# Two later attentions of a two-block transformer: transposes ahead of outputs, outputs taken one head later

**Profiler page.** One profiled execution on the slowest core, in us unless ns is written; L12 is line 12 of the kernel. 1 busy time (PEld: TensorE's weight loads), 2 busy tenths in 40 slices (PEclk: granted clock), 3 DMA queues, 4 the chain that ended last, 5 costly groups with the idle time before them and its releaser, 6 DMA issues.

```text
span 1718.3 us, 19984 instructions
## 1 busy us (share of the span) xinstructions
PE 1506.2 (88%) x7512; PEld 1114.9 (65%) x7512; DVE 1100.2 (64%) x2001; ACT 757.2 (44%) x1394; POOL 274.8 (16%) x317
## 2 busy tenths in 40 slices
PE   7999999999997777777777777778999999899999
PEld 7999989988883322222232322238788879778887
DVE  5459646765586666666666677457576556757654
ACT  5544455444443333333343343335455335755532
POOL 0000000000024333333333333322000001100000
PEclk9999999999999999999999999999999999999999
DMA  6754444453489999999999999962265653126553
GB/s 234 255 175 169 151 145 147 172 172 123 150 311 422 421 421 422 421 421 422 421 413 421 420 420 417 417 261 98 99 207 186 196 196 125 54 77 213 179 194 121
DMA packets 71040, 442.06 MB, mean 257 GB/s; under 512 B 7031, under 2 KB 9343, under 8 KB 25504
## 3 DMA queue, kind: packets, MB, share of 16 engines
q0 software_dynamic: 36864, 268.45, 37.7%
q1 hardware_dynamic: 30208, 163.59, 27.9%
q10 hardware_dynamic: 3872, 8.75, 1.5%
HBM read 439.70 MB, written 2.63 MB: 257 GB/s over the span
## 4 chain that ended last, share of the span: by engine, by line
PE 61%; DMA 25%; DVE 8%; ACT 3%; issue 2%; POOL 0%; ACTq 0%; SPq 0%; DVEq 0%; PEldq 0%; POOLq 0%
DMA arena<-experts,xn 24%; PE banks L1124 18%; PE banks L1153 18%; PE banks L1469 7%; PE banks L1184 7%; PE banks L1189 4%; DVE arena L2021 2%; DVE w_lo L1613 1%; PE banks L1279 1%; PE banks L1231 1%; PE banks L1302 1%; ACT xn L922 1%; ACT xn L926 1%; ACT xn L915 1%; PE banks L1316 0%
## 5 line engine op out<-in xcount | busy, mean ns | idle before, releaser
L1469 PE MATMUL banks<-arena,xn 128*128 128x512 f32 x1024 | 479.3, 613 | 161.4 <-ACT xn L926 161.4
L1613 DVE TENSOR_TENSOR w_lo<-raw,w_hi 128x2048 fp32r<-128x2048 f32 x154 | 352.6, 2290 | 229.9 <-PE banks L1153 109.9
L1469 PEld LDWEIGHTS banks<-arena,xn 128*128 128x128 f32 x1024 | 187.7, 192 | 450.9 <-ACT xn L926 260.1
L2021 DVE CUSTOM_DVE_ANT_0 arena<-arena,banks 128x1024 f32<-128x1024 f32 x256 | 312.2, 1219 | 213.1 <-DMA arena<-experts,xn 212.9
L637 ACT ACTIVATE w_hi<-raw 128x2048 fp32r<-128x2048 f32 x154 | 294.8, 1916 | 214.8 <-PE banks L1153 132.3
L572 POOL DMA_INDIRECT arena<-experts,xn x256 | 243.1, 949 | 433.5 <-PE banks L1469 383.6
L1124 PE MATMUL banks<-op,w_hi 128*128 128x256 f32 x2016 | 274.1, 286 | 2.3 <-ACT op L662 2.3
L1124 PEld LDWEIGHTS banks<-op,w_hi 128*128 128x128 f32 x2016 | 255.1, 192 | 6.6 <-ACT op L662 3.6
L1153 PE MATMUL banks<-w_hi,op 128*128 128x512 f32 x896 | 225.7, 391 | 6.4 <-ACT w_hi L637 3.3
L915 ACT ACTIVATE xn<-xn,stat 128x2 f32<-128x2 f32 x128 | 37.8, 295 | 394.6 <-DVE xn L2021 394.6
L1153 PEld LDWEIGHTS banks<-w_hi,op 128*128 128x128 f32 x896 | 167.9, 189 | 42.3 <-issue 8.0
(11 more groups left out here) (236 smaller groups left out, 1190.5 us busy)
## 6 DMA issues: line engine op xcount, KB each, us to landing
raw<-wstream SPq DMA_DIRECT2D x154, 1024.0 KB, 5.0
arena<-experts,xn POOLq DMA_INDIRECT x256, 13.2
xn<-mem_in ACTq DMA_DIRECT2D x2, 1024.0 KB, 5.0
scratch<-scratch ACTq DMA_DIRECT2D x1, 1536.0 KB
x<-x_in SPq DMA_DIRECT2D x2, 512.0 KB, 5.1
arena<-scratch ACTq DMA_DIRECT2D x1, 1024.0 KB, 7.2
arena<-keys_in ACTq DMA_DIRECT2D x1, 1024.0 KB, 5.0
out_dram<-x SPq DMA_DIRECT2D x4, 256.0 KB, 2.0
```

The source lines that it names most:

```text
L1469: mm = pe.matmul(sums[:, n, :], diag[:, s, :], rows[:, s, D + n * CW:D + (n + 1) * CW], start=(at == 0), stop=(at == PAIRS - 1), skip_grou ...
L1613: dve.tensor_tensor(w_lo[:, n % LO, :, :], raw[:, n % RAW, :, :], w_hi[:, n % HI, :, :].bitcast(F32), ALU.subtract).then_inc(lo_ready, 1)
L2021: dve.tensor_tensor_reduce(u, u, token_rows[k // PAIRS][:, :, :], 1.0, 0.0, ALU.mult, ALU.add, dots[:, s:s + 1]).then_inc(dot_ready, 1)
```

**Old kernel.**

| | us |
|---|---|
| time, median of 3 runs (1719.22 to 1722.07) | 1719.53 |
| the profiled execution: its time | 1720.11 |
| the profiled execution: its span | 1718.3 |
| PE busy (88% of the span) | 1506.2 |
| DVE busy (64%) | 1100.2 |
| ACT busy (44%) | 757.2 |
| `mema` with the pooling products, scores of the first head to the last take | 1182.09 to 1212.99 |
| `swa` and `memb`, scores of the third `swa` head to the start of the output projection | 1467.73 to 1513.00 |

**Computes.**

```python
def pool_mixer(u, pool_w, pool_scale):
    ...
    d = (window_sum / cnt[None, :, :, None] - uf).astype(u.dtype)
    mixed = jnp.einsum('bsgc,gcd->bsgd', d, pool_w)
    return mixed.reshape(B, S, MAIN_WIDTH) * pool_scale

def swa_sink_attention(q, k, v, sinks):
    ...
    m = jnp.maximum(jnp.max(s, axis=-1, keepdims=True), sink)
    e = jnp.exp(s - m)
    p = e / (jnp.sum(e, axis=-1, keepdims=True) + jnp.exp(sink - m))
    o = jnp.einsum('bnkgqp,bnpkd->bnqkgd', p.astype(vb.dtype), vb)
    ...

def memory_attention(q, mk, mv):
    s = jnp.einsum('bshd,bmhd->bhsm', q, mk).astype(jnp.float32) * (HEAD_DIM ** -0.5)
    p = jax.nn.softmax(s, axis=-1)
    o = jnp.einsum('bhsm,bmhd->bshd', p.astype(mv.dtype), mv)
    ...

for l in range(DEPTH_2):
    ...
    h = h + jnp.concatenate([main_out, mem_out], axis=-1) @ w_out[l]
    h = h + sq_relu_mlp(rmsnorm_2(h, norm_mlp[l]), w_up[l], w_down[l])
```

**Patch.** A tuple names the attentions in which PE transposes a head before it makes the previous head's output. `mema` and `swa` are added to it.

```diff
-TURN_FIRST = ("cross", "memb")
+TURN_FIRST = ("cross", "mema", "swa", "memb")
```

**Predicted.** DVE's late products were taken to bound the memory attention, PE and DVE to be nearly level in the window attention, the rest PE-bound. Plus 2.0 and plus 1.2 give plus 3.2 us: 1722.7 us, 8 in 10 between 1720.0 and 1725.0.

**Outcome.** Run time stayed within half a per cent, up by 0.32%.

The changed kernel takes 1725.77 us (median of 7 runs, 1725.32 to 1726.75), the kernel before, run beside it, 1720.12 us (1719.22 to 1722.07): the ratio is 1.0032, with a 95% interval of 1.0022 to 1.0042. It is slower by about 5.6 us; the forecast was 1722.7 us with a range up to 1725.0.

A forecast was written before the change was run, and what follows sets the result against it.

The forecast's parts named there:

- the loss beside the pooling: Memory attention: output 1 waits for output 0's late take, next pooling products start about 1.1 us later; plus 2.0 us in all.
- two window heads at 4.95 us: Window attention: output now follows the transposes, delaying next scores 0.65 to 0.8 us; 4.78 becomes about 4.95 us, some four pairs.
- about 1 us lost in the early heads: Window attention, early on: about 1 us lost around the weight's low part.
- the end gives something back: End of the window attention: the output of head 10 fills PE's wait for ACT's copy; gives back some, no size stated.
- the window stretch: Window attention as a whole: slower pairs and early loss, less what the end gives back; plus 1.2 us.
- The rival way to a faster kernel: Window heads: later take lets DVE normalise earlier, two heads 4.6 us; pooling hides half its loop; 1718.5 us, no own chance.

**Why the prediction was right or wrong.**

The main cause of the measured 5.6 us are two rings between PE and DVE, one in each attention, that the two parts of the change made longer. By the traces of before and after they are worth 2.1 us in the attention beside the pooling and 2.8 us in the window attention (2.2 in its steady pairs of heads, 1.4 in its early heads, less 0.7 at its end). The other 0.7 us is the granted clock, 1.7 us more in the window heads and 1.2 us less in a norm that the change does not touch, and 0.2 us ahead of the first attention.

**Right: the loss beside the pooling, 2.0 us forecast, 2.11 us measured.** The step said that an output would wait for a PSUM bank whose earlier output DVE takes only behind the low parts of the turn's pooling products, and that the next pooling products would come late by that. The trace after has just these waits, 1.09 and 1.66 us before the outputs. With the late take undone and all the rest of this part kept, they are gone and the stretch from the first scores to the projection takes 30.33 us, against 31.21 us before and 33.59 us with this part of the change alone. So the 2.11 us is a balance: the new order saves 0.9 us here, and the late take behind it costs some 3 us. The Trainium skill, "Perfetto Trace Analysis", section "Matmuls", asks that independent groups of matmuls rotate through PSUM banks so that the evacuation of one overlaps the next; here the banks rotate in all three kernels, and the trace adds that the rotation did not help where the evacuation was itself put behind the next group's work.

**Wrong in size, and the step that failed: two window heads at 4.95 us, measured 5.43.** The step had the right mechanism, that an output moved from the front of the transposes to their back delays the next scores, but took most of it to vanish in slack: +0.2 us for two heads. There is next to no slack. The transposes that wait for DVE, the next scores, their maxima, a take, a normalising and the next such transposes form a ring over two heads, and the output's 0.65 us stands in it in full: 4.78 + 0.65 = 5.43. DVE's wait for these scores grew by the same 0.65 us, from 0.15 to 0.80. With the new order on every second head alone (the odd ones, counted from 0), the output is out of the ring and two heads take 4.78 us, and the kernel 1719.95 us against 1720.32 us before. With the new order on all heads and the takes back at their old place it is 5.43 us again, with the takes alone moved 4.72 us. So in the steady window heads the order on PE costs, and in the other attention the late take: the same line of the change, two different parts of it. From the fifth to the eleventh head's transposes the three pairs took 5.01, 4.78 and 4.33 us before and 5.43, 5.43 and 5.44 us after, 2.2 us more; some four pairs at +0.2 us had been forecast.

**Wrong in size too: about 1 us lost in the early heads, measured 3.06 us** from the second to the fifth head's transposes, 9.58 us before and 12.64 us after. About 1.7 us of it is clock. With only the other attention changed, and so with these heads as before, the low clock fell into the same scores and the stretch took 11.24 us, 1.66 us more than before. The change itself costs 1.4 us at either clock: 12.64 against 11.24 us with the low clock, and 10.97 us (the window's change alone) against 9.58 us without it. With the takes at their old place, under the low clock, it was 12.11 us, so some 0.9 us is the order and 0.5 us the late take. The forecast had no term for the clock.

**Right in size, but not for the reason given: the end gives something back.** The step said that an output would fill PE's wait for ACT's copy at the last window head. From the eleventh head's transposes to the projection it took 14.66 us after and 15.39 us before, 0.73 us less. But from the twelfth head's transposes on, where that wait of 0.58 us was filled, only 0.05 us of it was won (12.76 against 12.81 us). The rest lies between the eleventh and the twelfth head's transposes, 2.58 us before and 1.90 us after, and the kernel with the takes alone moved has 1.90 us there too, its wait of 0.58 us still in place. The late take gave it back, by moving a take out of that gap. That the size agreed was luck.

So the window stretch was forecast at +1.2 us and measured +4.50: about 1.4 early, 2.2 in the steady pairs, 1.7 of clock, less 0.7 at the end. The whole forecast, 3.2 us, fell 2.4 us short; the steady pairs make 1.4 us of that, the early heads 0.4 us, and the clock, up here and down in the norm, another 0.4 us. The rival way to a faster kernel, two heads at 4.6 us because DVE would not wait for scores, was wrong: DVE waits for scores more than before.

**What stays open.** The window's change alone cost 3.8 us and the other alone 3.6 us by the medians (about 3.1 us each by the ratios, 1.0018), with intervals about 1.6 us wide to either side; the two together 5.6 us. The stretches repeat much better than the times (33.32 and 33.59 us; 5.43, 5.44 and 5.43 us), so the mechanism is safe, but how much of each median is the clock of a later stretch isn't settled. Whether the time of the kernel with the new order beside the pooling and the take put back (1718.92 us, ratio 0.9993, 0.9984 to 1.0003) is a gain isn't either. Nor was the late take run there with the order of before.

**What to carry to other kernels.**

Before two instructions of an engine change places, find the waits that go round between the engines and ask whether the one moved back lands between a released instruction and the one that the other engine waits for; there, as in the steady window heads, it can cost its full duration in every round, however busy the engines are on average. Delaying the emptying of a buffer is only free if what fills it next doesn't stand behind work that the emptying now waits for. A change with two parts in two places is best taken apart, since each part may cost in one place and be free in the other.

**What the runs showed of the hardware.**

The granted clock after the same wait differed from run to run. Before the 32 transposes of the second layer's norm PE waited 3.19 us in each trace. In three of the kernels, in this order the kernel before, the whole change, and the window's order alone with the takes at their old place, the row of these transposes reads:

```profile
1418.52 6.69 PE L1231 MATMUL banks<-arena,x 128*128 128x128 f32 x32 [3.19 <-DVE arena L1652]
```

```profile
1420.85 5.44 PE L1231 MATMUL banks<-arena,x 128*128 128x128 f32 x32 [3.19 <-DVE arena L1652]
```

```profile
1417.72 3.81 PE L1232 MATMUL banks<-arena,x 128*128 128x128 f32 x32 [3.19 <-DVE arena L1653]
```

The granted clock from 1410 to 1430 was 0.83, 0.91 and 1.00 there. The same 32 instructions took between 3.81 and 6.69 us, so of the two levels, 1.2 and 2.4 GHz, they ran at the higher one throughout in one run and at the lower one for a longer or shorter part in the others. Likewise the scores behind a wait of 2.41 us in the window heads took 1.48 us in the kernel before and 2.75 us with the attention beside the pooling changed alone, where this wait was untouched; behind the longer wait of 3.06 us they took 2.77 us with the whole change and 1.48 us with the window's change alone. The Trainium skill, "TensorE: Matmul & The Clock Gate", section "HAM oscillation — how this bites in real kernels", tells of waits that send the clock of a matmul kernel down again and again; the traces here agree that the low clock follows waits, and add that behind one and the same wait it may or may not come. A single trace of such a kernel can therefore be off by 1 to 3 us in one stretch, half of what this change did in all, and stretches have to be compared at the same granted clock.
